# A projection kernel whose stores are waited for slot by slot, with two token tiles taken in turn at the border of its halves

## The chip, the cores and the metric

One Trainium2 chip, one of its cores. The metric is the device time of one execution in microseconds, the median of three runs. The core has five engines that run their own instruction queues and wait for each other by semaphores: TensorE (PE, matmuls and turns of 128x128 blocks by an identity), VectorE (DVE), ScalarE (ACT), GpSimd (POOL) and SyncE (SP, which issues DMAs here).

## The reference

One transformer layer for 2048 tokens of 1024 numbers: three kinds of attention, then a convolutional gated feed-forward. Only its first line of work matters here, the projection:

```
h = rmsnorm(x, g_mix_pre)          # x 2048 x 1024
z = h @ w_in                       # split into the queries, keys, values and gates of all heads
...
mix = concat(o_a, o_b, o_c) @ w_out
x = x + rmsnorm(mix, g_mix_post)
f = conv_glu_ffn(rmsnorm(x, g_ffn_pre), w_up, conv_w, conv_b, w_down)
out = x + rmsnorm(f, g_ffn_post)
```

## The kernel before, in words

`project` (lines 118 to 1120) runs before compression, attention and feed-forward. Every matmul is done three times, on a rounded upper part and a rest of each operand ("hi" and "lo"), and the large products by a 7-product scheme of Strassen's kind on 2x2 blocks.

The tokens are done in two halves of 8 tiles of 128 tokens. In each half first the **token tiles** t: ACT takes the root of a tile's mean square (`root`, L487 and L489), DVE scales it (`normalise`, L762 and L764), PE turns it into PSUM (`turn_x`, L983), ACT copies the upper parts out (`upper_b`, L506 or L510; `take_first`, L532), DVE writes the rests (`lower_b`, L780 or L784), and PE multiplies the tile with the value weights in two parts of 24 matmuls, `direct(t, 0)` and `direct(t, 1)` (L1014). These weights come in 8 chunks (`load_wv`, `upper_wv` L495 on ACT, `lower_wv` L769 on DVE or L687 on POOL), anew in each half. For tiles 4 to 7 of a half sums for the 7 products are made too: two by DVE (`sums_t`, L797 and L799), two by POOL (L702, L703), their upper parts by ACT (`upper_t`, L541) and the rests by DVE (`lower_t`, L806).

Then come the half's 14 **items** g, a block pair of w_z each (one single block at each end of the list): ACT and DVE split the raw weights (`upper_a` L557, `lower_a` L819; POOL makes four sums, `sums_a`, L716 to L721), PE does 7 products of 12 matmuls (`product`, L1056; 4 in a single), and their results go through four 512-wide output slots, st_hi and st_lo: `take_c11` (ACT, L601), `add_p7` (DVE, L851), `take` (DVE, L873), `upper_z` (ACT, L613), `lower_z` (DVE, L840); SP stores each slot (`store_item`). Product 5 of an item waits for its `add_p7`, product 6 for `take(g, 3)`. Kinds of items differ in how they leave: "split" as rows, "folded" with many small pieces, "wide" and "four" turned again by PE and stored as values.

Orders of work are written out by hand, per engine, at the end of each engine's block. At the border of the halves the last item of the first half runs beside the first two token tiles of the second: turns of tiles 8 and 9 stand between its products, and SP loads the value weights again.

## Time and profile before

| | |
|---|---|
| median of three runs | 3210.82 us (3207.73 to 3210.88) |
| profiled execution, its own time | 3208.35 us |
| its span, first to last instruction | 3206.6 us |
| PE busy | 3072.8 us, 96% of the span |
| DVE, ACT, POOL busy | 2058.5, 1472.7, 1212.9 us |
| granted TensorE clock in 210 to 212, 276 to 278, 374.7 to 377 us | 1.00, 0.50, 0.50 |
| DMA engines, q1 | 40.7% of 16 engines' span |

PE is busy in nearly all of the span, so the time is PE's work and the stretches in which PE stands. A row of a timeline gives the start in the span, the length in us, the engine and line, output and inputs, and in brackets how long the engine had been idle and what released it. A stretch of equal instructions is one row, with xcount. The length of a PE row runs to the end of its last matmul, so it overlaps the next row a little.

### The profile page before, as it was taken

Reading aid. Unit: us, or ns where it says so; the run is one execution under the profiler, and the core shown is the slowest. Engines: PE = TensorE matmul, PEld = TensorE weight load, DVE = VectorE, ACT = ScalarE, POOL = GpSimd, SP = SyncE. Lnnn points to the kernel's source line nnn. Section 1 sums busy time; section 2 is a strip of 40 time slices with the busy share of each in tenths; the row PEclk is TensorE's granted clock in tenths of the full one; section 3 lists DMA queues with packets and bytes.
Section 4 is the critical chain, followed back from the end, with each engine's and each line's share of the span. In section 5 each row is a group of like instructions: output and inputs, shape, how many; then the busy total and the mean of one; then the engine's idle time right before and its main releaser. Section 6 shows DMA issues by size and latency. Waiting matters only on the chain. (4 is left out here: it accounts for less than half of the span.)

```text
span 3206.6 us, 44802 instructions
## 1 busy us (share of the span) xinstructions
PE 3072.8 (96%) x16122; PEld 2503.0 (78%) x16122; DVE 2058.5 (64%) x3930; ACT 1472.7 (46%) x2657; POOL 1212.9 (38%) x845
## 2 busy tenths in 40 slices
PE   8999899999898999999989989999999999999998
PEld 7888788878776776666668878888888788888887
DVE  5565465546767887777754577777646477777443
ACT  5332443226666876666643354444434244444332
POOL 2443244320000014443120088888300598885010
PEclk9999999999999999999999999999999999999999
DMA  4454645458778843442224532222465322222553
GB/s 139 146 179 132 180 131 173 136 155 211 190 187 200 205 103 81 106 107 62 83 73 126 165 105 79 92 80 79 158 210 200 108 79 86 79 92 101 186 200 105
DMA packets 262538, 425.57 MB, mean 133 GB/s; under 512 B 126800, under 2 KB 162896, under 8 KB 250320
## 3 DMA queue, kind: packets, MB, share of 16 engines
q1 hardware_dynamic: 252752, 385.28, 40.7%
q0 software_dynamic: 9568, 37.43, 3.7%
q8 instruction: 131, 2.15, 0.3%
q14 instruction: 87, 0.71, 0.1%
HBM read 304.19 MB, written 126.84 MB: 134 GB/s over the span
## 5 line engine op out<-in xcount | busy, mean ns | idle before, releaser
L1056 PE MATMUL z_banks<-ops,z_area 128*128 128x512 f32 x1720 | 438.2, 393 | 18.0 <-DVE z_st_lo L851 11.5
L3120 PE MATMUL f_banks<-f_wt 128*128 128x512 f32 x1776 | 406.1, 389 | 0.0
L1056 PEld LDWEIGHTS z_banks<-ops,z_area 128*128 128x128 f32 x1720 | 323.9, 189 | 88.2 <-issue 14.2
L3120 PEld LDWEIGHTS f_banks<-f_wt 128*128 128x128 f32 x1776 | 333.3, 188 | 69.2
L2509 POOL TENSOR_TENSOR f_wt<-f_wt_f,f_wt 128x1024 fp32r<-128x1024 f32 x132 | 320.0, 2448 | 60.2 <-ACT f_wt L2637 59.3
L1991 ACT ACTIVATE w_small<-w_small,a_stats 128x128 f32<-128x128 f32 (+3 forms) x510 | 257.2, 517 | 110.4 <-DVE a_stats L2077 82.0
L3091 PE MATMUL f_banks<-low,f_wt 128*128 128x512 f32 x704 | 274.7, 390 | 0.0
L2077 DVE CUSTOM_DVE_ANT_0 w_small<-a_s_ps,near 128x128 f32<-128x128 f32 (+2 forms) x456 | 165.7, 392 | 109.7 <-PE a_s_ps L1877 84.6
L2918 DVE SCALAR_TENSOR_TENSOR near<-w_small,vk,near 128x1024 f32<-128x1024 f32 x88 | 232.3, 2640 | 1.7
L1921 PE MATMUL a_ot_ps<-a_turned_w,vs 128*64 128x256 f32 (+3 forms) x1452 | 221.4, 428 | 0.0
L3091 PE MATMUL f_banks<-f_oo,f_wt 128*128 128x512 f32 x704 | 217.0, 389 | 2.1 <-issue 1.5
L1888 PE MATMUL a_t_ps<-idt,w_small 128*128 128x128 f32 x1092 | 214.2, 282 | 4.9 <-DVE a_turned_w L1980 2.6
L1980 ACT ACTIVATE a_turned_w<-a_t_ps 128x512 f32<-128x512 f32 (+3 forms) x255 | 137.3, 546 | 150.4 <-PE a_t_ps L1888 150.4
L2918 DVE SCALAR_TENSOR_TENSOR w_small<-w_small,vk 128x1024 f32<-128x1024 f32 x88 | 157.7, 1792 | 62.0 <-ACT w_small L2697 62.0
L2929 DVE TENSOR_TENSOR f_wt<-f_wt_f,f_wt 128x512 fp32r<-128x512 f32 x88 | 60.7, 690 | 206.0 <-ACT f_wt L2710 205.8
L3056 PE MATMUL f_banks<-f_wt,f_oo 128*128 128x512 f32 x768 | 179.4, 392 | 1.4 <-DVE f_wt L2472 1.4
L1921 PEld LDWEIGHTS a_ot_ps<-a_turned_w,vs 128*64 128x64 f32 x1452 | 106.2, 137 | 93.4 <-issue 76.3
L1980 DVE COPY a_turned_w<-a_t_ps 128x512 f32<-128x512 f32 (+3 forms) x255 | 158.7, 624 | 18.3 <-PE a_t_ps L1888 16.5
L1056 PE MATMUL z_banks<-low,z_area 128*128 128x512 f32 x560 | 169.1, 392 | 0.2 <-DVE z_st_lo L873 0.2
L2707 ACT ACTIVATE f_wt<-f_wt_f 128x1024 fp32r<-128x1024 f32 x74 | 78.4, 1059 | 196.7 <-DMA f_wt_f<-in_w_ffn 196.4
L2702 ACT ACTIVATE near<-near 128x1024 f32<-128x1024 f32 x44 | 46.8, 1064 | 265.2 <-DVE near L2918 265.2
L3056 PEld LDWEIGHTS f_banks<-f_wt,f_oo 128*128 128x128 f32 x768 | 142.8, 188 | 31.6 <-DVE f_wt L2472 2.7
(304 smaller groups left out, 7124.0 us busy)
## 6 DMA issues: line engine op xcount, KB each, us to landing
f_wt_f<-in_w_ffn SPq DMA_DIRECT2D x74, 512.0 KB, 4.0
z_area_f<-in_w_z SPq DMA_DIRECT2D x54, 512.0 KB, 5.3
low<-z_hi SPq DMA_DIRECT2D x48, 512.0 KB, 8.1
f_raw_f<-in_w_ffn SPq DMA_DIRECT2D x22, 1024.0 KB, 4.8
f_wt_f<-in_w_ffn SPq DMA_DIRECT2D x22, 1024.0 KB, 5.3
g_up<-near SPq DMA_DIRECT2D x44, 512.0 KB, 2.6
f_wt_f<-g_up SPq DMA_DIRECT2D x88, 256.0 KB, 4.3
low<-z_lo SPq DMA_DIRECT2D x39, 512.0 KB, 8.4
```

Source lines behind the costliest of these rows:

```text
L1056: last = pe.matmul(banks[:, bank, :], w[:, c * P:(c + 1) * P], rows[:, c * 512:(c + 1) * 512], start=(first and c == 0 and q == 0), stop=( ...
L1888: ins = pe.transpose(t_ps[:, b % TB, i, :], weights(n)[:, x * P:(x + 1) * P], idt[:])
L1921: ins = pe.matmul(ot_ps[lines, at:at + count * P], values, rows, start=(x == mine[0]), stop=(x == mine[-1]), skip_group_check=True)
L1980: ins = eng.activation(out, src, ACT.Copy) if e == 0 else eng.tensor_copy(out, src)
L1991: act.activation(weights(n), weights(n), ACT.Exp, bias=negm[:, n % 32:n % 32 + 1], scale=-1.0, accum_out=total).then_inc(weighed, 1)
L2077: dve.tensor_tensor_reduce(weights(n)[:, a:z], s_ps[:, c % SB, 0:z - a], table[:, at + a:at + z], -0.125, floor, ALU.add, ALU.min, low).th ...
L2509: pool.tensor_tensor(a_lo(n, first, count), src, a_hi(n, first, count).bitcast(F32), ALU.subtract)\
L2707: act.activation(hi, raw, ACT.Copy).then_inc(wdh_done, 1)
L2918: dve.scalar_tensor_tensor(out=acc[b], in0=u[:, b, i:HALF + i], scalar=cw[:, b, i, j:j + 1], in1=acc[b], op0=ALU.mult, op1=ALU.add).then_i ...
L3056: last = pe.matmul(mix[:, k, n * 512:(n + 1) * 512], oo[:, k, part, c, :], w_part(w, c)[:, n, :], start=(c == 0 and i == 0), stop=(c == DC ...
L3091: last = pe.matmul(banks[:, 4 * (n % 2) + bank, :], w[:, c * P:(c + 1) * P], rows[:, c * 512:(c + 1) * 512], start=(first and c == 0 and x ...
L3120: last = pe.matmul(banks[:, 2 * t + n, :], g[:, tok], w[:, n, :], start=(d == 0 and x == 0), stop=(d == NF - 1 and x == 2))
```

## The change

All edits but the last are in `project`.

- **Stores.** `wait_slots`, a wait for all four slots' earlier stores at the first write of an item, is replaced by `wait_slot`, for the slots that an instruction overwrites (more after "four" and "wide" items), at `take_c11`, `add_p7`, `take` and `upper_z`; `add_p7` after a wide item waits for PE's turns of it instead. The first memsets of a "four" or "wide" item wait for all slots. DVE does `add_p7` ahead of `lower_z(g, 0)`.
- **Token tiles 4 to 7.** DVE's `lower_t(t)` stands one tile later; that of the last tile after the first `lower_a` of the items; PE's wait for it moves from product 0 of the first item to product 1.
- **Border of the halves.** PE does direct(8, 0), direct(9, 0), the turn of tile 10, direct(8, 1), direct(9, 1); ACT and DVE do root and normalise of tile 10 within the last item; SP loads chunk 0 of the weights ahead of the store of slot 3.
- **The start.** The gain row is loaded ahead of the identity. `lower_b(0)` reads the turned banks themselves, so ACT takes weight chunks 7 and 4 before `take_first(0)`, which now waits for `lower_b(0)`. PE does 16 turns of the identity after the first turn of x.
- **Feed-forward.** In the first block of the second half DVE does `add_p5` ahead of `lower_b(1, 6)`.

```
@@ -289,3 +289,3 @@
             if n == 0:
-                eng.wait_ge(tl_done, 4 * half + 3)
+                eng.wait_ge(t34_done, 4 * half + 3)
             elif n == 1:
@@ -295,3 +295,8 @@
 
-        def wait_slots(eng, g):
+        def wait_stored(eng, g, slots):
+            for s in sorted(slots):
+                if stores_before(g, s):
+                    eng.wait_ge(stored[s], stores_before(g, s))
+
+        def wait_slot(eng, g, s):
 
@@ -301,5 +306,8 @@
                     eng.wait_ge(d_out[k], 64 * 2 * (half + 1))
-            for s in range(4):
-                if stores_before(g, s):
-                    eng.wait_ge(stored[s], stores_before(g, s))
+            slots = {s, s // 2 * 2}
+            if kind_of(g) == "folded":
+                slots.add(s // 2 * 2 + 1)
+            if any(kind_of(i) in ("four", "wide") for i in range(max(g - 2, 0), g)):
+                slots.add(max(s - 1, 0))
+            wait_stored(eng, g, slots)
 
@@ -403,7 +411,6 @@
                 elif kind == "wide":
-                    if s == 1:
-                        rows = slice(half * HD, (half + 1) * HD)
-                        for i, block in enumerate((q, p)):
-                            for m in range(4):
-                                store_values(g, m, block, rows, slice(4 * m, 4 * m + 4), 4 * i + m + 1)
+                    if s in (1, 2):
+                        rows, i = slice(half * HD, (half + 1) * HD), 2 - s
+                        for m in range(4):
+                            store_values(g, m, (q, p)[i], rows, slice(4 * m, 4 * m + 4), 4 * i + m + 1)
                 else:
@@ -412,4 +419,4 @@
             load_x(0)
-            sp.dma_start(idt[:], ident).then_inc(id_in, 16)
             sp.dma_start(g_row, g_pre.partition_broadcast(P)).then_inc(g_in, 16)
+            sp.dma_start(idt[:], ident).then_inc(id_in, 16)
             for c in CHUNKS[:3]:
@@ -457,5 +464,6 @@
                             load_x(t)
+                        load_wv(1, 0)
                     store_item(g, 3)
                     if last and half == 0:
-                        for c in CHUNKS[4:]:
+                        for c in CHUNKS[5:]:
                             load_wv(1, c)
@@ -475,6 +483,6 @@
                 act.wait_ge(x_in[k], 16 * (t // 2) + 16)
-                if t in (8, 9):
+                if t in (8, 9, 10):
                     act.wait_ge(p_done, p0(PER_HALF - 1))
                     squares = area_f[:, 4096:4608].bitcast(BF16)
-                elif t in (10, 11, 12):
+                elif t in (11, 12):
                     act.wait_ge(p_done, p0(PER_HALF - 1) + 6)
@@ -528,3 +536,3 @@
                 elif i == 0:
-                    pass
+                    act.wait_ge(bl_done, 1)
                 elif half and i == 2:
@@ -591,3 +599,3 @@
                 act.wait_ge(p_done, p0(g) + 3)
-                wait_slots(act, g)
+                wait_slot(act, g, 0)
                 bank = banks[:, 0, :]
@@ -608,2 +616,3 @@
                 act.wait_ge({3: c22_done, 2: c21_done}.get(s, c12_done), (g if s == 1 else pairs_before(g)) + 1)
+                wait_slot(act, g, s)
                 src = lo_slot(s).bitcast(F32)
@@ -619,5 +628,6 @@
             upper_b(0)
-            take_first(0)
-            for c in CHUNKS[2:5]:
+            for c in CHUNKS[2:4]:
                 upper_wv(0, c)
+            take_first(0)
+            upper_wv(0, CHUNKS[4])
             root(1)
@@ -632,3 +642,3 @@
                             take_first(t + 1)
-                    if t + 2 < t0 + 8:
+                    if t + 2 < t0 + 8 and t != 8:
                         root(t + 2)
@@ -671,2 +681,3 @@
                         upper_wv(1, 0)
+                        root(10)
                     upper_z(g, 2)
@@ -777,4 +788,6 @@
                     hi, lo = (tile.rearrange("p k (c n) -> p k c n", n=512)[:, :, :, cols(t)] for tile in (ops[:, 8:10, :], low[:, 0:2, :]))
-                    dve.wait_ge(ff_done, 4 * half + i + 1)
-                    first = first_f[:, i, :].rearrange("p (k c q) -> p k c q", k=2, q=P)
+                    first = bt.rearrange("p (k c) q -> p k c q", k=2)
+                    if t:
+                        dve.wait_ge(ff_done, 4 * half + i + 1)
+                        first = first_f[:, i, :].rearrange("p (k c q) -> p k c q", k=2, q=P)
                     dve.tensor_tensor(lo, first, hi.bitcast(F32), ALU.subtract)\
@@ -812,2 +825,4 @@
                 order = (PZ11, PZS1, PZS3).index(first)
+                if g % PER_HALF == 0 and first == PZ11:
+                    dve.wait_ge(t34_done, 4 * (g // PER_HALF) + 4)
                 dve.wait_ge(ah_done, total(g, 4, 1) + order + 1)
@@ -845,3 +860,6 @@
                 dve.wait_ge(p_done, p0(g) + 4)
-                wait_slots(dve, g)
+                if g and kind_of(g - 1) == "wide":
+                    dve.wait_ge(v_turned, turn_total(g - 1) + 4)
+                else:
+                    wait_slot(dve, g, 3)
                 dve.wait_ge(e2_done, pairs_before(g) + 1)
@@ -864,3 +882,4 @@
                     dve.wait_ge(e1_done, g + 1)
-                    wait_slots(dve, g)
+                if s < 3 or kind == "plain":
+                    wait_slot(dve, g, s)
                 out, left = lo_slot(s).bitcast(F32), lo_slot(s).bitcast(F32) if s == 3 else e
@@ -877,2 +896,3 @@
                 if kind_of(g) in ("four", "wide"):
+                    wait_stored(dve, g, range(4))
                     for i in range(4):
@@ -909,3 +929,3 @@
                             sums_t(t + 1)
-                    if t + 2 < t0 + 8:
+                    if t + 2 < t0 + 8 and t != 8:
                         normalise(t + 2)
@@ -913,4 +933,6 @@
                         lower_b12(t + 1)
-                        lower_t(t + 1)
+                    if t >= t0 + 4 and t < t0 + 7:
+                        lower_t(t)
                 lower_a(g0, PZ11)
+                lower_t(t0 + 7)
                 lower_a(g0, PZS1)
@@ -936,4 +958,4 @@
                         lower_wv(1, 5)
-                    lower_z(g, 0)
                     add_p7(g)
+                    lower_z(g, 0)
                     if not last:
@@ -955,2 +977,4 @@
                     take(g, 1)
+                    if last and half == 0:
+                        normalise(10)
                     if kind_of(g) == "four":
@@ -1027,3 +1051,3 @@
                     pe.wait_ge(al_done, total(g, 3, 1) + (1 if a in (PZ11, PZ12) else 2 if a in (PZS1, PZS2) else 3))
-                if n == 0 and i == 0:
+                if n == 0 and i == 1:
                     pe.wait_ge(tl_done, 4 * half + 4)
@@ -1091,7 +1115,14 @@
             turn_x(0)
+            keep_turning(pe, banks[:, 7, :], idt, 16)
             for half in range(2):
                 t0, g0 = 8 * half, PER_HALF * half
-                for t in range(t0, t0 + 8):
+                if half:
+                    direct(8, 0)
+                    direct(9, 0)
+                    turn_x(10)
+                    direct(8, 1)
+                    direct(9, 1)
+                for t in range(t0 + 2 * half, t0 + 8):
                     direct(t, 0)
-                    if t + 1 < t0 + 8 and t != 8:
+                    if t + 1 < t0 + 8:
                         turn_x(t + 1)
@@ -2989,5 +3020,7 @@
                     add_p7(n)
-                    if n % NF == 0:
-                        lower_b(hf, 6)
+                    if n == 0:
+                        lower_b(0, 6)
                     add_p5(n)
+                    if n == NF:
+                        lower_b(1, 6)
                     if n == 0:
```

DVE's order in the last token tiles of the first half and the first item. L788/L801 is `lower_b12`, L806/L819 `lower_t`, L784/L797 `lower_b`, L819/L834 `lower_a`. Before:

```order
L788 TENSOR_TENSOR z_area<-z_banks,z_area 128x512
L806 TENSOR_TENSOR ops<-ops_f,ops 128x16x128
L784 TENSOR_TENSOR low<-z_banks,low 128x4x128
L797 TENSOR_TENSOR ops_f<-z_banks,z_area_f 128x4x128
L799 TENSOR_TENSOR ops_f<-z_banks,ops_f 128x4x128
L788 TENSOR_TENSOR z_area<-z_banks,z_area 128x512
L806 TENSOR_TENSOR ops<-ops_f,ops 128x16x128
L819 TENSOR_TENSOR z_area<-z_area_f,z_area 128x1024 x3
```

Now:

```order
L797 TENSOR_TENSOR low<-z_banks,low 128x4x128
L810 TENSOR_TENSOR ops_f<-z_banks,z_area_f 128x4x128
L812 TENSOR_TENSOR ops_f<-z_banks,ops_f 128x4x128
L801 TENSOR_TENSOR z_area<-z_banks,z_area 128x512
L819 TENSOR_TENSOR ops<-ops_f,ops 128x16x128
L834 TENSOR_TENSOR z_area<-z_area_f,z_area 128x1024
L819 TENSOR_TENSOR ops<-ops_f,ops 128x16x128
L834 TENSOR_TENSOR z_area<-z_area_f,z_area 128x1024 x2
```

The long `lower_t` has moved behind the sums of the next tile, and the last one behind the first `lower_a`.

ACT's order at the border of the halves, from `take_first(9)` on. L495/L503 is `upper_wv`, L613/L622 `upper_z`, L487/L495 and L489/L497 `root` in the kernel before and in the changed one. Before:

```order
L532 ACTIVATE z_area_f<-z_banks 128x1024
L613 ACTIVATE z_st_hi<-z_st_lo 128x512
L495 ACTIVATE z_area<-z_area_f 128x658
L613 ACTIVATE z_st_hi<-z_st_lo 128x512
L495 ACTIVATE z_area<-z_area_f 128x658
L613 ACTIVATE z_st_hi<-z_st_lo 128x512
L495 ACTIVATE z_area<-z_area_f 128x658 x2
L487 ACTIVATE z_area_f,near<-z_area_f 128x1024
```

Now:

```order
L540 ACTIVATE z_area_f<-z_banks 128x1024
L622 ACTIVATE z_st_hi<-z_st_lo 128x512
L503 ACTIVATE z_area<-z_area_f 128x658
L495 ACTIVATE z_area_f,near<-z_area_f 128x1024
L497 ACTIVATE near<-near 128x1
L622 ACTIVATE z_st_hi<-z_st_lo 128x512
L503 ACTIVATE z_area<-z_area_f 128x658
L622 ACTIVATE z_st_hi<-z_st_lo 128x512
```

The root of tile 10 has moved from behind the last chunks of weights to between chunk 0 and `upper_z` of slot 2.

## Rows read from the trace of the kernel before

**Rows 1.** Who TensorE (PE) waited for, 0 to 1100 us: us in total, times, longest.
```profile
PE z_banks L1056 <- DVE z_st_lo L851: 11.5, 7, 2.9
PE z_banks L1056 <- DVE z_area L819: 6.5, 2, 3.6
PE z_banks L1014 <- DVE low L784: 5.1, 4, 1.3
```

**Rows 2.** Timeline of PE, the start: start, us, engine, line, operation [idle before <-releaser].
```profile
10.09 1.94 PE L983 MATMUL z_banks<-idt,z_area_f 128*128 128x128 f32 x8 [10.09 <-DVE z_area_f L764]
15.39 0.64 PE L1014 MATMUL z_banks<-z_area,ops 128*128 128x320 f32 x1 [3.36 <-DVE low L780]
20.63 1.04 PE L983 MATMUL z_banks<-idt,z_area_f 128*128 128x128 f32 x8
```

**Rows 3.** Timeline of DVE, the start.
```profile
14.11 1.23 DVE L780 TENSOR_TENSOR low<-z_area_f,ops 128x1024 fp32r<-128x1024 f32 x1 [3.18 <-ACT z_area_f L532]
17.52 2.17 DVE L764 SCALAR_TENSOR_TENSOR z_area_f<-z_area_f,near 128x1024 f32<-128x1024 f32 x1
```

**Rows 4.** Line 73 alone, the turns before the feed-forward: ns min/median/max, first to last.
```profile
L73 PE MATMUL f_banks<-idt x16: 272/273/421, 1649.3 to 1651.5; 128*128 128x128 f32 x16
```

**Rows 5.** Timeline of DVE and PE, token tile 6 of the first half.
```profile
64.30 2.29 DVE L806 TENSOR_TENSOR ops<-ops_f,ops 128x2048 fp32r<-128x2048 f32 x1 [2.58 <-ACT ops L541]
66.51 0.68 DVE L784 TENSOR_TENSOR low<-z_banks,low 128x512 fp32r<-128x512 f32 x1
67.25 3.90 PE L1014 MATMUL z_banks<-z_area,low 128*128 128x320 f32 x24 [1.22 <-DVE low L784]
```

**Rows 6.** Timeline of DVE, POOL, ACT and PE, from token tiles to items.
```profile
85.24 4.51 DVE L819 TENSOR_TENSOR z_area<-z_area_f,z_area 128x1024 fp32r<-128x1024 f32 x2
443.30 2.26 POOL L721 TENSOR_TENSOR z_area_f<-z_area_f 128x512 f32<-128x512 f32 x1
449.11 0.60 ACT L587 ACTIVATE kc_f<-z_banks 128x512 f32<-128x512 f32 x1 [0.99 <-PE z_banks L1056]
444.47 0.73 PE L1056 MATMUL z_banks<-ops,z_area 128*128 128x512 f32 x2 [3.58 <-DVE z_area L819]
```

**Rows 7.** Timeline of ACT, SP and PE, the first folded item's stores and the item after.
```profile
208.22 0.60 ACT L601 ACTIVATE z_st_hi<-z_banks 128x512 fp32r<-128x512 f32 x1 [6.38 <-DMA z_lo<-z_st_lo]
195.80 2.35 SPq L364 DMA_DIRECT2D z_lo<-z_st_lo  x1
210.28 2.96 PE L1056 MATMUL z_banks<-ops,z_area 128*128 128x512 f32 x12 [1.38 <-DVE z_st_lo L851]
```

**Rows 8.** Timeline of SP, ACT and PE, the item after the first wide one.
```profile
255.41 15.10 SPq L389 DMA_DIRECT2D v_heads<-z_st_hi  x16
272.10 0.60 ACT L601 ACTIVATE z_st_hi<-z_banks 128x512 fp32r<-128x512 f32 x1 [11.92 <-DMA v_heads<-z_st_hi]
274.16 4.59 PE L1056 MATMUL z_banks<-ops,z_area 128*128 128x512 f32 x12 [2.90 <-DVE z_st_lo L851]
```

**Rows 9.** Timeline of PE, SP, ACT and DVE, border of the halves.
```profile
364.71 0.31 PE L1014 MATMUL z_banks<-z_area,ops 128*128 128x320 f32 x1
374.74 0.64 PE L1014 MATMUL z_banks<-z_area,ops 128*128 128x320 f32 x1 [6.22 <-POOL z_area L687]
385.04 1.03 PE L983 MATMUL z_banks<-idt,z_area_f 128*128 128x128 f32 x8
359.30 0.98 SPq L316 DMA_DIRECT2D z_area_f<-in_x  x2
365.46 0.63 ACT L613 ACTIVATE z_st_hi<-z_st_lo 128x512 fp32r<-128x512 f32 x1
377.69 1.04 ACT L487 ACTIVATE z_area_f<-z_area_f 128x1024 bf16<-128x1024 f32 x1
375.15 0.68 DVE L873 TENSOR_TENSOR z_st_lo<-z_banks,kc_f 128x512 f32<-128x512 f32 x1
```

**Rows 10.** Timeline of DVE, first block of the feed-forward's second half.
```profile
2550.52 2.29 DVE L2860 TENSOR_TENSOR low<-low_f,f_norms 128x2048 fp32r<-128x2048 f32 x1 [6.60 <-ACT f_norms L2634]
```

6 lines of the change are left out of this document (3 added, 3 removed).

## The prediction

> **What bounds the kernel now.** I read the page first: PE is busy in 96% of the span, and on the chain of work that ended last PE's matmuls have nearly all of the feed-forward. So time is won only where PE stands, or where its clock is low. The second view is PE's list of waits, which says how much there is and for whom: in the projection PE stood 11.5 us in seven places for `add_p7`, 6.5 us in two for the first `lower_a` of a half's items and 5.1 us in four for `lower_b` [rows 1]. Beside these stand single waits, at the start and at the border of the halves, which the third view, the timeline, shows [rows 2, 9]. The whole list has some 31 us without the start, all of it in the stretch that the change edits. PE takes its work in order and nothing after the projection has a date of its own that I could find, so a wait taken out there should move all that follows.
>
> The second thing that the timeline shows is the clock. Twelve matmuls of an item take 2.96 us, and 4.59 us behind the wide item's wait of 2.90 us [rows 7, 8]: the granted clock was at the lower of its two levels there (1.2 GHz, not 2.4), and that costs 1.6 us more. It did not fall behind a wait of 1.38 us [rows 7].
>
> **The start.** PE begins to turn tile 0 at 10.09, and each of the 8 turns takes twice what it does at 20.63 (1.94 us against 1.04 for the eight) [rows 2]. Then it stands until 15.39 for `lower_b(0)`, which ran at 14.11 for 1.23 us [rows 2, 3], and the first 24 matmuls need 5.24 us (15.39 to 20.63). At full clock they need about 3.7 (the 24 matmuls of one part take 3.90 us to the end of the last, whose tail overlaps what follows [rows 5]). The change takes a 1 us copy out from ahead of `lower_b(0)`, so that would end near 14.4, and puts 16 turns into the gap: by the turns of tile 0 these take 2.1 us at full and 3.9 us at half clock, so they end between 14.1 and 15.9. I take 15.3 for the first matmul, now at full clock, and 19.0 for the end of the part. But then tile 1 is late: its normalise starts at 17.52 and takes 2.17 us [rows 3], and it hangs on a root that still has three chunks of weights and the same copy ahead of it on ACT. The gain row's earlier issue may give some tenths. So the turn of tile 1 moves from 20.63 to about 19.7: a gain of 0.9 us, between a loss of 0.5 (clock not up, 15.9 + 5.2 = 21.1) and a gain of 1.4.
>
> Whether turns lift the clock decides this term's sign. The 16 turns ahead of the feed-forward show it: their median is 273 ns and their longest 421 [rows 4], so the clock rose while PE did nothing but turns. The Trainium skill (TensorE: Matmul & The Clock Gate, Part 4: PE-mode transpose) says the opposite: that full clock does not engage for transposes, since they don't count as PE activity in the same way. By that rule the term would be the loss of 0.5. The row differs, and I go by the row.
>
> **Token tiles 4 to 7.** In the last two tiles of each half `lower_t` takes 2.29 us of DVE just when `lower_b` of the next tile could run [rows 5]; `lower_b` comes at 66.51 and PE has waited 1.22 us for it. Moved one tile later, `lower_t` falls behind the sums and `lower_b12`, where DVE idles for 2.6 us waiting for ACT today [rows 5]. Per tile DVE has some 7.4 us of work (2.29, four or five steps of 0.68, a normalise of 2.2 [rows 3, 5]) against PE's 8.2 (two parts and a turn), and `lower_b` then ends some 2 us before PE needs it. I take all four waits, 5.1 us; 3.5 if a rest remains.
>
> **From tiles to items.** Here `lower_t(7)` stood ahead of the first `lower_a`, and the two `lower_a` from 85.24 took 4.51 us with POOL beside them [rows 6]. With the order turned round `lower_a` is done about 1 us before PE has finished the tiles, and `lower_t(7)` has the 2.7 us of product 0. In the first half, whose item 0 is a single block without sums, the wait of 2.95 us goes and the 1.6 us of low clock with it: 4.5. In the second half the first item is a pair. PE waited 3.58 us before 444.47, and product 0 ended at 449.1 where ACT copies its result [rows 6]. Product 1 needs `lower_a` of the sums, and POOL's fourth sum ended only at 445.56 [rows 6], 8.3 us after the last tile's first part (440.9, where the wait began, less 3.7). POOL starts no earlier than before in relation to PE. Product 0 would begin at 440.9 and end at 443.6, but product 1 can't begin before the sum's end plus one `lower_a` of 1.23 us, some 446. So **a new wait of about 2.4 us stands at product 1**, and product 1 comes 3 us earlier than 449.1. If the clock falls over it, 1.4. I take 2.5; bounds 0.7 and 5.3.
>
> **The items.** After a folded item `take_c11` runs when its small pieces have landed, at 208.22, and `lower_z` and `add_p7` queue behind it [rows 7]. Now `add_p7` comes first and waits for slots 2 and 3 alone, issued from 195.80 on [rows 7], so landed long before, even if they took the 6 us of slot 0's. Product 5 starts without the 1.38 us. What is late next is `take(g, 3)`, behind `take_c11`, `lower_z` and a `lower_a` (0.60 + 0.69 + 1.06 on ACT + 1.23 + 0.69 after 208.22 gives 211.8 at the latest), and product 6 asks for it at 211.6. So of each wait I keep 0.2 back. After a wide item SP issues 16 stores from 255.41 to 270.5, and `take_c11` waited until 272.10 for the last [rows 8]. Now `add_p7` waits for PE's own turns, and `take_c11` for slot 0 alone, whose last stores are the ninth and tenth of sixteen; I estimate their landing near 268, with the last eight issued in the five us to 270.5 and 1.6 us from issue to landing, as for the last (270.5 to 272.10). Product 5 starts at 271.3 without a wait: 2.90 + 1.6 of low clock in the first half, 2.9 in the second, which I count without a low clock. With the three folded waits of 1.4 to 1.7 and one of 0.3 (all in the 11.5 us) I count 7.1 us in the first half and 4.6 in the second; at the worst 4.4 and 3.0, at the best 7.7 and 4.9. The 0.9 us in the last item of the first half hang on loads of weights, and stay.
>
> **The border.** From 364.71 PE does three parts (11.0 us at full clock), but the turn of tile 10 comes only at 385.04: 6.22 us are the wait for chunk 0, and about 3 are low clock behind it [rows 9]. Now chunk 0 is issued behind the two x loads, at 360.3 [rows 9], and not behind the store of slot 3. I estimate that it lands by 366, when the three have shared the queues for 6 us. PE ends direct(8, 0) at 368.4 and goes to direct(9, 0), which needs `take(13, 1)`, done on DVE at 375.8 today [rows 9]. That stands behind a chain: ACT is free at 366.1, chunk 0 takes 0.7 (658 elements, where the 1024 of a square take 1.04), the root of tile 10, queued ahead of `upper_z`, some 1.5 (1.04 for the square [rows 9], and an estimate of 0.45 for the two short steps), then `upper_z` 0.63, `lower_z` 0.69, `take` 0.69: near 370.5. So PE waits about 2.1 us, does direct(9, 0), the turn and both second parts until 382.3, and waits about 0.7 us more for tile 10's `lower_b`, since ACT takes tile 8's result out first. Direct(10, 0) begins near 383.0 and began at 389.5 (385.04, a turn and one part). Gain 6.5; 3 if the clock falls or the load is late, 9 without the waits.
>
> **The feed-forward.** `lower_b(1, 6)` ran from 2550.52 for 2.29 us [rows 10], `add_p5` behind it, and product 6 needs both. Now `add_p5` is long done: 0.7 us, at least nothing.
>
> **The sum.** 0.9 + 5.1 + 4.5 + 2.5 + 7.1 + 4.6 + 6.5 + 0.7 = 31.9 us. The profiled execution took 3208.35 us, 1.75 more than its span, and lies 2.5 us under the median of the three runs, though within them. That gives 3176.5 from the profile and 3178.9 from the median; I take **3178**. All ends together would give 15 and 40 us, 3193 and 3169.
>
> **Rivals.**
> 1. *New waits in place of the old.* The tile-border and half-border terms have a wait left by my own working (2.4 and 2.1 us), with the clock's fall behind them. If both run to 4 us with low clock, each costs some 3.5 us more, and residues at the other places 3 more: 31.9 - 10 = 22, **3188**. For it: waits of 2.90 us brought the low clock. Against it: 1.38 did not. Chance 0.17.
> 2. *Own-slot waits buy nothing at folded items*, since `take_c11` still waits for the same stores, and `take(g, 3)` behind it holds product 6 for the whole time: 4 us less, **3182**. Against it: product 6 comes 2.7 us after product 5. Chance 0.08.
> 3. *Turns don't lift the clock*: 1.4 us less, **3179.5**. Against it stands [rows 4]. Chance 0.07. The skill's rule on transposes would have it so.
> 4. *A later stage keeps its own date* (weight copies on POOL's queue, loads of the compression), and half of the gain is given back: **3194**. For it only the DMA queue's 40%, against it that every load there is issued behind PE's own last products. Chance 0.05.
> 5. *Slower.* Direct(9, 0), moved ahead of direct(8, 1), stands for `take(13, 1)`, and with it `upper_z` behind chunk 0's load and the root. Each us that chunk 0 lands after 366.1 is a us of PE. The border itself breaks even at a landing near 372.6, 12 us after issue. To eat all the rest it would have to land another 25 us later, and 6.4 us more for a slower kernel: **3217** at a landing near 404. Chance 0.02.
>
> **How the numbers follow.** My forecast has 0.61. Its own range is 3172 to 3185. To the range I add rivals 1 to 3 and most of 4: 3169 to 3195. About 0.2% (6.4 us) is what a measurement of this kernel can tell from no change, and all cases but the slower one and part of the fourth gain more: faster 0.94, same 0.04, slower 0.02.
>
> **What would show it.** In PE's list of waits `add_p7` should fall from 11.5 us to under 2, `lower_b` of tiles 4 to 7 to nothing, the first `lower_a` from 6.5 to under 1 with a new entry for the sums' `lower_a` of about 2.4; at the border a wait of about 2 us for a `take` in place of 6.2 for POOL. Low clock should be gone behind the wide item and behind the first half's tiles. The forecast is wrong if the span after the projection changes by more than 3 us, or if the border's wait is longer than 4.

## The result, and the profile after

The changed kernel takes 3176.28 us (median of 4 runs, 3172.82 to 3176.96), the kernel before 3209.78 us (4 runs beside it, 3207.73 to 3210.88): ratio 0.9894, 95% interval 0.9877 to 0.9911, so 33.5 us or 1.1% faster. The profiled run took 3175.9 us with a span of 3174.1, against 3206.6. The forecast was 3178.

That agreement hides errors that cancel. The table counts by marks that both traces have: turns of a tile on PE, and ACT's copies of product 0 of an item (L587, now L595). "Again" is a second profile of the changed kernel (run e8 below).

| stretch, up to the mark | before | after | again | gain in the stretch | predicted |
|---|---|---|---|---|---|
| start, up to the turn of tile 4 | 45.09 | 41.55 | 41.81 | 3.5 / 3.3 | 0.9 |
| tiles 4 to 7 and first item, to item 1 | 102.86 | 91.57 | 91.83 | 7.75 / 7.75 | 7.05 |
| items of half 0, to its last item | 346.66 | 328.32 | 328.49 | 7.05 / 7.1 | 7.1 |
| border, to the turn of tile 11 | 393.18 | 368.69 | 369.88 | 6.15 / 5.1 | 6.5 |
| tiles and pair item of half 1, to its second item | 468.18 | 440.07 | 441.43 | 3.6 / 3.45 | 5.05 |
| items of half 1, to the last | 707.96 | 674.53 | 676.06 | 5.3 / 5.15 | 4.6 |
| all behind it, to the end of the span | 3206.6 | 3174.1 | 3174.6 | -0.9 / 0.1 | 0.7 |

(The 5.1 us for the tiles' waits are halved over the two halves.)

PE's list of waits after, from 0 to 1080 us, in us in total, times, longest, against [rows 1]:

```profile
PE z_banks L1080 <- DVE z_area L834: 3.2, 1, 3.2
PE z_banks L1038 <- DVE z_st_lo L892: 2.0, 1, 2.0
PE z_banks L1080 <- DVE z_st_lo L892: 2.0, 3, 1.3
...
PE z_banks L1038 <- DVE low L793: 0.6, 1, 0.6
```

The 11.5 us for `add_p7` and the 5.1 us for `lower_b` of tiles 4 to 7 have no entry any more. Left are 2.0 us in three places for `take` (L892), and three single waits, which the next timelines place.

The start, DVE and PE in order of time, against [rows 2, 3]:

```profile
6.32 0.16 DVE L773 RECIPROCAL near<-near 128x1 f32<-128x1 f32 x1 [5.46 <-ACT near L497]
7.95 1.94 PE L1007 MATMUL z_banks<-idt,z_area_f 128*128 128x128 f32 x8 [7.95 <-DVE z_area_f L775]
9.68 3.62 PE L73 MATMUL z_banks<-idt 128*128 128x128 f32 x16
10.98 1.23 DVE L793 TENSOR_TENSOR low<-z_banks,ops 128x1024 fp32r<-128x1024 f32 x1 [2.06 <-ACT ops L514]
12.95 0.53 PE L1038 MATMUL z_banks<-z_area,ops 128*128 128x320 f32 x1
...
15.51 1.28 DVE L775 SCALAR_TENSOR_TENSOR z_area_f<-z_area_f,near 128x1024 f32<-128x1024 f32 x1
16.84 1.09 PE L1007 MATMUL z_banks<-idt,z_area_f 128*128 128x128 f32 x8
```

The whole start stands 2.1 us earlier from its first turn on (7.95, not 10.09): normalise of tile 0 (RECIPROCAL, L773) waits for ACT's root and not for the gain row. `lower_b(0)` is done at 12.2, PE turns on until its first matmul at 12.95, and the part then takes 3.9 us where it took 5.24. Normalise of tile 1 (L775) takes 1.28 us where it took 2.17 [rows 3].

Items of half 0, after a folded item (first row) and after the wide one, against [rows 7, 8]:

```profile
200.61 2.96 PE L1080 MATMUL z_banks<-low,z_area 128*128 128x512 f32 x12 [0.28 <-DVE z_st_lo L892]
...
243.02 15.09 SPq L397 DMA_DIRECT2D v_heads<-z_st_hi  x16
253.27 8.32 PE L1080 MATMUL z_banks<-ops,z_area 128*128 128x512 f32 x36
255.82 0.60 ACT L609 ACTIVATE z_st_hi<-z_banks 128x512 fp32r<-128x512 f32 x1 [8.04 <-DMA v_heads<-z_st_hi]
```

ACT's `take_c11` still waits 8 us for a store, but PE runs 36 matmuls through that time without a stop, at 0.23 us each: no wait and no low clock.

The border, SP, ACT and PE, against [rows 9]:

```profile
342.07 0.43 SPq L329 DMA_DIRECT2D z_area_f<-in_w_v  x1
...
348.08 0.76 ACT L503 ACTIVATE z_area<-z_area_f 128x658 fp32r<-128x658 f32 x1 [0.21 <-DMA z_area_f<-in_w_v]
352.31 0.38 PE L1038 MATMUL z_banks<-z_area,ops 128*128 128x320 f32 x1 [2.05 <-DVE z_st_lo L892]
364.95 0.41 PE L1038 MATMUL z_banks<-z_area,ops 128*128 128x320 f32 x1 [0.56 <-DVE low L793]
368.69 1.04 PE L1007 MATMUL z_banks<-idt,z_area_f 128*128 128x128 f32 x8
```

Chunk 0 is taken 6 us after its issue, direct(9, 0) waits 2.05 us for `take(13, 1)` and direct(10, 0) 0.56 us for `lower_b`: the two waits that were forecast as 2.1 and 0.7.

From token tiles to the pair item of half 1, POOL, DVE and PE, against [rows 6]:

```profile
410.82 1.27 DVE L834 TENSOR_TENSOR z_area<-z_area_f,z_area 128x1024 fp32r<-128x1024 f32 x1 [1.04 <-ACT z_area L565]
411.09 2.15 POOL L729 TENSOR_TENSOR z_area_f<-z_area_f 128x512 f32<-128x512 f32 x1
412.01 3.37 DVE L819 TENSOR_TENSOR ops<-ops_f,ops 128x2048 fp32r<-128x2048 f32 x1
413.19 3.32 POOL L730 TENSOR_TENSOR z_area_f<-z_area_f 128x512 f32<-128x512 f32 x1
416.48 1.25 POOL L732 TENSOR_TENSOR z_area_f<-z_area_f 128x512 f32<-128x512 f32 x1
417.84 4.58 DVE L834 TENSOR_TENSOR z_area<-z_area_f,z_area 128x1024 fp32r<-128x1024 f32 x3 [2.45 <-POOL z_area_f L732]
419.12 5.05 PE L1080 MATMUL z_banks<-ops,z_area 128*128 128x512 f32 x14 [3.17 <-DVE z_area L834]
```

This is the new wait at product 1. POOL's third sum (L730) takes 3.32 us where its fourth, alone, takes 1.25, and the 14 matmuls behind the wait take 5.05 us where at full clock, by the 36 above, they take 3.2.

In the feed-forward `lower_b(1, 6)` now stands behind `add_p5` (2512.32) and runs from 2518.80 for the 2.29 us that it took [rows 10]:

```profile
2518.80 2.29 DVE L2891 TENSOR_TENSOR low<-low_f,f_norms 128x2048 fp32r<-128x2048 f32 x1 [5.79 <-ACT f_norms L2665]
```

PE's wait for product 6 there, before and after, got 0.66 us shorter, where 0.7 was predicted:

```profile
2553.56 1.19 PE L3091 MATMUL f_banks<-f_norms,f_wt 128*128 128x512 f32 x2 [6.52 <-DVE w_small L2886]
```

```profile
2521.20 1.19 PE L3124 MATMUL f_banks<-f_norms,f_wt 128*128 128x512 f32 x2 [5.86 <-issue]
```

Behind the projection nothing was edited but this, and yet the gain of 33.4 us at its end was 30.2 once the attention had begun, and 32.5 at the end of the span. Of the 3.2 us lost, 1.5 went in the compression, where three waits of PE are longer. Two of them, before and after (the third is 0.33 us and was 0.17):

```profile
721.50 4.56 PE L73 MATMUL c_vc_ps<-idt 128*128 128x128 f32 x40 [1.13 <-PEq L130]
729.37 1.24 PE L1251 MATMUL c_hid<-c_x_lo,ops 128*128 128x260 f32 x8 [0.98 <-DVE c_x_lo L1300]
```

```profile
688.68 4.56 PE L73 MATMUL c_vc_ps<-idt 128*128 128x128 f32 x40 [1.74 <-PEq L130]
697.24 1.24 PE L1282 MATMUL c_hid<-c_x_lo,ops 128*128 128x260 f32 x8 [1.69 <-DVE c_x_lo L1331]
```

The other 1.7 us went at the start of the attention (from its first matmul to ACT's third copy of `a_ot` 18.7 us, and 17.0 before). The same 28 us around the change from the compression to the attention, of before and of after (busy us and counts of PE, PEld, DVE, ACT, POOL, then the granted clock, DMA share and GB/s):

```profile
749.00:777.00 28.00, 23.75 (x134) 18.96 (x133) 15.55 (x74) 15.30 (x42) 1.80 (x1) 0.82 0.80 189
```

```profile
716.00:744.00 28.00, 23.91 (x124) 19.91 (x123) 13.46 (x63) 13.22 (x34) 1.80 (x1) 0.70 0.80 186
```

A mean of 0.82 over 28 us is 10 us at the lower clock, 0.70 is 17 us: 7 us more at half speed can cost 3.4 us at most, and cost no more than the 1.7, since PE also waits for other engines in that stretch. Neither loss is shown to come from the change: e8, the same kernel, has 1.12 and 1.25 us for those two waits.

### The profile page after: what moved, and what is told of

Same layout as the page of the kernel before. It is cut to its first block and busy times, and to the rows that moved or that the text cites. A ratio compares the mean times of both kernels' runs of the same rounds, so it can differ in the third digit from the quotient of the medians.

```text
span 3174.1 us, 44910 instructions
## 1 busy us (share of the span) xinstructions
PE 3066.0 (97%) x16138; PEld 2501.5 (79%) x16138; DVE 2058.5 (65%) x3930; ACT 1472.0 (46%) x2657; POOL 1211.7 (38%) x845
## 3 DMA queue, kind: packets, MB, share of 16 engines
q1 hardware_dynamic: 252752, 385.28, 41.4%
```

## The experiments

Marks are those of the table. Where one whole time is given, it is of one execution.

**e1: the gain row behind the identity again.**

```diff
-            sp.dma_start(g_row, g_pre.partition_broadcast(P)).then_inc(g_in, 16)
             sp.dma_start(idt[:], ident).then_inc(id_in, 16)
+            sp.dma_start(g_row, g_pre.partition_broadcast(P)).then_inc(g_in, 16)
```

> The changed kernel with one thing put back: the load of the identity is issued ahead of the load of the gain row again. The changed kernel's first turn starts at 7.95 us behind a normalise of tile 0 that waited for ACT's root (6.32), and the turn of tile 1 at 16.84. Theory A: the place in SP's order decides when the gain row is there, and 2.1 of the 3.5 us won at the start are this swap: normalise(0) waits for the gain row again and starts near 8.4, the first turn near 10.1, the turn of tile 1 near 18.9 (2.1 later), and every later mark of the projection is 2.1 us later. Rival B: in the run of the changed kernel the row merely landed early: normalise(0) still at 6.3, first turn 7.95, turn of tile 1 at 16.8 (within 0.3). Whole time by A about 3178, by B about 3176.

Timeline of DVE in this run:

```profile
8.90 0.16 DVE L773 RECIPROCAL near<-near 128x1 f32<-128x1 f32 x1 [8.04 <-DMA near<-in_g_mix_pre]
```

First turn at 10.53, turn of tile 1 at 19.42, each 2.58 us later than in the first profile; item 1 at 94.14, 2.57 later, half a us more than theory A expected. Theory A holds for the marks up to the border; there the clock falls, and at the last item this run is 3.6 us behind. The whole time was 3176.0 all the same, since the part behind the projection ran 3.5 us shorter (2496.1 from the last item's mark to the end of the span, not 2499.6).

**e6: the kernel before with the gain row first.** The same two lines, the other way round, in the kernel before.

> The kernel before with one thing of the change alone: the gain row is loaded ahead of the identity. Before, normalise(0) started at 8.46 behind the gain row, the first turn at 10.09, the turn of tile 1 at 20.63. Theory A: normalise(0) starts at 6.3 behind ACT's root, first turn 7.95, the turn of tile 1 at 18.5 (2.1 earlier), so that the split from the turned banks and the turns of the identity are worth the other 1.4 to 1.7 of the 3.79 us. Rival B: the row lands no earlier or the identity becomes the wait: first turn at 9.5 to 10.1 and the turn of tile 1 within 0.5 of 20.63; the whole start gain is then owed to the split and the turns.

Normalise of tile 0 at 6.01, first turn at 7.64, turn of tile 1 at 18.47: theory A. Whole time 3203.8 us, the kernel before beside it 3203.2. At the end of the projection 1.0 of the 2.2 us is left. Most of the rest went in half 1 behind its wide item, a place that the edit doesn't touch. PE there, in the kernel before and in this one:

```profile
620.73 2.96 PE L1056 MATMUL z_banks<-ops,z_area 128*128 128x512 f32 x12 [2.88 <-DVE z_st_lo L851]
```

```profile
618.32 4.30 PE L1056 MATMUL z_banks<-ops,z_area 128*128 128x512 f32 x12 [2.89 <-DVE z_st_lo L851]
```

The same wait to 0.01 us, once with the clock's fall behind it and once without: 1.34 us.

**e2: no turns of the identity at the start.**

```diff
             turn_x(0)
-            keep_turning(pe, banks[:, 7, :], idt, 16)
```

> The changed kernel without the 16 turns of the identity behind the first turn (nothing is lost from the output). With them TensorE is busy 9.68 to 12.95 us and the first direct part runs at the full granted clock from 13.3 on (24 matmuls of 320 and 338 columns in 3.9 us), and the turn of tile 1 is at 16.84, which is also when normalise(1) is done (16.79). Theory A: the turns are what lifted the clock: without them the part starts up to 0.7 us earlier (12.24, when lower_b(0) is done) but its matmuls run at the lower of the two clocks for its first 3 us, so the turn of tile 1 comes at 17.2 to 18.0, 0.4 to 1.2 us later. Rival B: turns of the identity do nothing for the clock, the part runs as fast without them: it starts at 12.2, ends at 16.1, and the turn of tile 1 waits for normalise(1) until 16.8, as before: difference 0 at every later mark.

PE in this run:

```profile
11.96 0.64 PE L1038 MATMUL z_banks<-z_area,ops 128*128 128x320 f32 x1 [2.37 <-DVE low L793]
...
17.08 1.03 PE L1007 MATMUL z_banks<-idt,z_area_f 128*128 128x128 f32 x8
```

The part starts 1.0 us earlier and takes 5.1 us, not 3.9: up to 15.0 its matmuls come every 0.27 us, then every 0.15. Without turns the clock is low, so theory A has the mechanism; but the turn of tile 1 is 0.24 us later (0.5 counted from the first turn), under the 0.4 to 1.2 expected, and by tile 2 (25.27 against 25.23) next to nothing is left of it, or 0.3 counted from the first turn. Whole time 3174.1 us. That the first part is slow without the turns and fast with them speaks against the Trainium skill (TensorE: Matmul & The Clock Gate, Part 4: PE-mode transpose), by which turns don't engage the full clock.

**e3: own-slot waits alone, in the kernel before.** The functions `wait_stored` and `wait_slot` with their calls, `add_p7` ahead of `lower_z`, and the wide item's stores in two lots, as in the diff of the change.

> The kernel before with only the own-slot waits (each copy, sum and split waits for the stores of its own slots, the sum of product 7's bank stands ahead of the split of slot 0, and a wide item's values go out in two lots). Theory A: the waits at product 6 and at the items behind wide ones are what the stores cost: product-0 copies of half 0's items are 7.1 us earlier by item 13 than before, those of half 1's items 5 more, 12 us at the end of the projection (range 10.5 to 14), and the whole time falls by about the same, less or more by where the low clock falls behind the projection (3196 to 3201). Rival B: the same waits come back behind another store or behind the split of slot 0, since the slots of one bank pair still go out in one order: under 6 us at the end of the projection.

Last item of half 0 at 340.37 (6.3 us earlier, 7.0 counted from the turn of tile 1, which came 0.7 late), end of the projection at 696.89, 11.1 earlier, whole time 3196.4 against 3208.0: theory A.

**e4: the splits of the T sums alone.**

```diff
-                        lower_t(t + 1)
+                    if t >= t0 + 4 and t < t0 + 7:
+                        lower_t(t)
                 lower_a(g0, PZ11)
+                lower_t(t0 + 7)
```

> The kernel before with only the moves of the splits of the T sums: each split stands one tile later in DVE's order, that of the half's last tile behind the split of the first item's first block, and product 1 instead of product 0 of a half waits for them. Theory A: in half 0 this gives all that the changed kernel won between tile 4 and the first item (7.7 us at product 0's copy of item 0), in half 1 3.6 us again with a new wait of about 3 us at product 1 behind the split of the first item's sums, 11 us at the end of the projection (9.5 to 13). Rival B: the wait at product 1 in half 1 is not due to this move but to the earlier start that the border gives (the raw block lands late for it): here, with the border as before, product 1 waits under 1.5 us and half 1 gives 5 us, 12.8 together.

From the turn of tile 1 to item 0 it is 7.76 us shorter than before; from the turn of tile 11 to the second item of half 1, 3.56 (71.44, not 75.00); end of the projection 11.7 earlier, whole time 3200.0 against 3208.0. PE's waits in this run:

```profile
PE z_banks L1060 <- DVE z_area L821: 3.2, 1, 3.2
```

So the wait at product 1 belongs to this move and not to the border's earlier start. Theory A.

**e5: the border alone.** PE's order of parts, the load of chunk 0, and the root and normalise of tile 10.

> The kernel before with only the edits at the border of the halves: parts of tiles 8 and 9 in turn, tile 10 normalised and turned between them, chunk 0 of half 1 loaded ahead of the store of slot 3, root and normalise of tile 10 in the last item. Marks: end of the last item of half 0 and the turn of tile 11, which was at 393.18 before, 365.5 from product 0 of the last item. Theory A: the border's gain stands by itself: from product 0 of the last item of half 0 to the turn of tile 11 it is 6.2 us shorter (5.5 to 7.0), at every mark behind it the kernel is that much earlier, and whole time falls by 6 us to about 3203. Rival B: the border gains only where the stores' waits in the last item are gone too, since chunk 0 still waits on SP behind the item's stores and ACT's copies still wait for all slots: the stretch is 1 to 3 us shorter and the rest of the gain is missing.

From product 0 of the last item to the turn of tile 11: 41.48 us, not 46.52, so it gains 5.0 us, under theory A's 5.5 to 7.0 and well over rival B's 1 to 3. The waits are nearly those of the whole change, but behind the first of them the clock fell, as in e8:

```profile
369.37 0.55 PE L1018 MATMUL z_banks<-z_area,ops 128*128 128x320 f32 x1 [2.27 <-DVE z_st_lo L875]
383.37 0.41 PE L1018 MATMUL z_banks<-z_area,ops 128*128 128x320 f32 x1 [0.40 <-DVE low L782]
```

Whole time 3200.7 against 3203.2. Theory A's 6 us of whole time did not come. At the end of the projection 3.5 us are left: as in e6, the stretch across the wide item of half 1 grew by 1.4.

**e8: the changed kernel again, and e7: the fourth sum ahead of the third,** on one chip.

```diff
-                pool.tensor_tensor(s3, raw[:, 0], raw[:, 2], ALU.subtract).then_inc(s_done, 1)
                 pool.wait_ge(s_done, done + 2)
                 pool.tensor_tensor(s4, raw[:, 1], s2, ALU.subtract).then_inc(s_done, 1)
+                pool.tensor_tensor(s3, raw[:, 0], raw[:, 2], ALU.subtract).then_inc(s_done, 1)
...
-                    dve.wait_ge(s_done, 4 * pairs_before(g) + 4)
+                    dve.wait_ge(s_done, 4 * pairs_before(g) + 3)
```

> The changed kernel once more, as the measure for the run beside it. Theory A (place of each instruction sets the marks up to the end of the projection): every mark of the projection within 0.3 us of the first profile, turn of tile 1 at 16.8, wait at product 1 of half 1's first item 3.2, end of the projection at 684; between the end of the projection and the start of attention the low clock takes 3 us again, if it hangs on the shift. Rival B: marks and low clock vary from run to run by several us: the end of the projection or the stretch behind it differs by over 1.5 us.

> The changed kernel with one more edit: in each pair item POOL makes the fourth sum ahead of the third, and DVE's split of the first two sums waits for three sums done and not four (the third is first read by the other split). Theory A: the wait of 3.17 us at product 1 of half 1's first item, and the 5 us at the lower clock behind it, are POOL's chain of four sums beside DVE's two splits of T sums: with the fourth sum third in line, DVE's split of the first two starts at 415.5 to 416.5 and not 417.84, product 1 waits 0.7 to 2.0 us, the low clock behind it goes or shrinks, and product 0's copy of the next item is 1.3 to 4.5 us earlier; whole time 1.5 to 4.5 us under that of the changed kernel. Rival B: DVE itself holds it (its two splits of T sums end at 415.4 and the split then takes its turn only when the sums that share its port are through): the fourth sum takes 3.3 us there in the third's place, the split starts at 417 or later and the wait stays over 2.4; no difference of the whole times above 1 us.

e8 took 3177.03 us (3174.3 to 3180.0; 0.9902 of before, 0.9887 to 0.9917). Its marks agree to 0.3 us up to the border, where it loses 1.0, so theory A's 0.3 for all marks fell; at the last item it is 1.53 us later, just over rival B's 1.5. The waits there are alike (2.07 and 0.40); what differs is the clock. Windows of the first profile and of e8:

```profile
348.00:360.00 12.00, 9.95 (x68) 9.69 (x68) 7.44 (x10) 5.26 (x9) 3.03 (x2) 1.00 0.68 217
```

```profile
348.00:360.00 12.00, 9.93 (x58) 9.66 (x57) 6.99 (x10) 5.31 (x9) 2.85 (x2) 0.86 0.68 217
```

e7 took 3172.53 us, and its wait at product 1 was still 2.93 us. POOL and DVE:

```profile
414.42 3.20 POOL L731 TENSOR_TENSOR z_area_f<-z_area_f 128x512 f32<-128x512 f32 x1
...
417.73 3.46 DVE L834 TENSOR_TENSOR z_area<-z_area_f,z_area 128x1024 fp32r<-128x1024 f32 x2 [1.24 <-POOL z_area_f L731]
```

The other sum now takes the 3.2 us: whichever stands third meets DVE's split of 2048 elements (413.12 to 416.49) and ends 1.1 us after it, as if it had begun only then. The wait is rival B's, by a mechanism between the two: DVE does hold the sum, by running beside it. Rival B's "no difference of the whole times above 1 us" did not hold: the medians differ by 4.5 us and the two profiled executions by 2.4, of which 0.55 are there at the end of the projection and 1.9 come behind it, in code that is the same in both. That these 1.9 are not the edit's fits the spread behind the projection (see below), but no run here shows it.

**e9: the four sums on DVE** (pair item at the head of half 1 only). `sums_first(0)` makes the first two, `(1)` the fourth, `(2)` the third.

```diff
+                if half:
+                    sums_first(0)
                 lower_a(g0, PZ11)
+                if half:
+                    sums_first(1)
                 lower_t(t0 + 7)
                 lower_a(g0, PZS1)
+                if half:
+                    sums_first(2)
```

> The changed kernel, but the four sums of half 1's first pair item are made by DVE and not by POOL (two ahead of its split of the first block, the fourth behind that, the third last). Marks: from the turn of tile 15 to product 0's copy of the next item (38.8 to 39.0 us in two profiles of the changed kernel), and the wait at product 1 of the first item (3.2 and 3.3). Theory A: POOL's sums stand still while DVE's split of 2048 elements beside them runs (3.2 to 3.3 us for a sum of 1.3 in two orders of the sums), and that is the wait: on DVE the four sums take 0.69 each, the split of T sums runs 2.5 and not 3.37, the split of the first two sums ends at about 417.0 on the scale of the first profile (419.1 there), so product 1 waits 0.7 to 1.5 us and the stretch is 1.7 to 2.4 us shorter, 3.4 to 4.1 if the low clock behind the wait goes too. Rival B: DVE's own queue is the bound: 2.8 us of sums more on it put the split of the first block and the splits behind it as much later, product 0 waits instead and the stretch is within 0.7 of 38.8.

DVE and PE:

```profile
410.72 0.68 DVE L846 TENSOR_TENSOR z_area_f<-z_area_f 128x512 f32<-128x512 f32 x1
...
413.78 2.29 DVE L822 TENSOR_TENSOR ops<-ops_f,ops 128x2048 fp32r<-128x2048 f32 x1
...
415.98 1.22 DVE L837 TENSOR_TENSOR z_area<-z_area_f,z_area 128x1024 fp32r<-128x1024 f32 x1
...
417.25 3.01 PE L1105 MATMUL z_banks<-ops,z_area 128*128 128x512 f32 x12 [0.28 <-DVE z_area L837]
```

With no sum beside it the split takes 2.29 us, not 3.37, and product 1 waits 0.28, with 0.7 more a product later. The stretch from the turn of tile 15 to the next item's copy is 35.62 us, not 38.80 and 38.98, and the matmuls run at full clock: 3.2 and 3.4 us shorter, theory A with the low clock gone, at or just under its 3.4 to 4.1. Whole time 3171.91 us (3167.9 to 3174.7).

**e10: turns of the identity in the two waits,** 18 ahead of direct(9, 0), 26 ahead of product 1.

```diff
                     direct(8, 0)
+                    keep_turning(pe, turned_tile(10).rearrange("p c q -> p (c q)"), idt, 18)
                     direct(9, 0)
...
+                        if g == PER_HALF and i == 1:
+                            keep_turning(pe, banks[:, 1, :], idt, 26)
                         product(g, i)
```

> The changed kernel with turns of the identity put into two of its waits: 18 ahead of tile 9's first part at the border of the halves (a wait of 2.0 to 2.3 us) and 26 ahead of product 1 of half 1's first item (3.2 us). No wait goes by this. Theory A: a wait of TensorE costs twice, by itself and by the lower clock behind it (records of 3.4 us at 0.5 behind both waits in three of four profiles, behind the second alone in the first): with the waits filled both low stretches are gone from the record, the turn of tile 11 comes 1.0 to 1.7 us earlier than the 369.8 of the repeated profile and the stretch from the turn of tile 15 to product 0's copy of the next item is 1.0 to 1.8 us under 38.8. Rival B: turns of the identity do not hold the clock, as they hardly mattered at the start (0.3 us there): both low stretches stay and the stretches are as before, or up to 0.5 us longer by turns that run past the end of the wait.

PE at product 1, and windows at the border and there:

```profile
415.53 3.00 PE L73 MATMUL z_banks<-idt 128*128 128x128 f32 x26
...
418.88 3.48 PE L1080 MATMUL z_banks<-ops,z_area 128*128 128x512 f32 x14 [0.35 <-DVE z_area L834]
```

```profile
348.00:360.00 12.00, 11.81 (x86) 11.56 (x85) 6.93 (x10) 5.29 (x9) 2.77 (x2) 1.00 0.81 244
414.00:424.00 10.00, 9.65 (x56) 8.21 (x55) 6.20 (x5) 3.81 (x8) 8.23 (x5) 1.00 0.43 133
```

The 14 matmuls take 3.48 us, not 5.05; that stretch is 37.25 us (1.55 and 1.7 less), the turn of tile 11 comes at 368.46 (1.4 before e8's). Theory A. At the border this only makes sure of what the first profile had by chance: from the last item to the turn of tile 11 the three traces with these turns (e10, e11, e12) take 40.25 to 40.45 us; of the seven with the border's edits and without the turns, the first profile takes 40.37 and six, in which the clock falls there, 41.4 to 41.95. Whole time 3174.69 us (3171.0 to 3175.0).

**e11: e9 with the 18 turns at the border; e12: that, and 10 turns at the end of the compression** (one chip).

```diff
             last.then_inc(vc_done, 1)
+            keep_turning(pe, hid[:, 0, :], idt, 10)
```

> The changed kernel with both edits that paid in the two runs before: the four sums of half 1's first pair item on DVE, and 18 turns of the identity ahead of tile 9's first part at the border. Theory A: the two gains are of different places and add up: no low stretch of the granted clock between the first and the last product of the projection, the stretch from product 0's copy of half 0's last item to the turn of tile 11 at 40.4 us, that from the turn of tile 15 to product 0's copy of half 1's second item at 35.6, product 0's copy of the last item at 671.5 us and the whole time 3170 (3167 to 3173), 4 to 7 us under the changed kernel. Rival B: with the border shorter the raw block lands too late for DVE's sums, which then hold product 0: the second stretch is over 36.5 and the copy of the last item at 672.5 or later.

> The same with 10 more turns of the identity on TensorE behind the last product of the compression, where in all profiles but two a stretch at the lower clock begins (10 to 20 us of it before the attention is under way). Theory A: that stretch, too, comes from TensorE's waits just ahead of it (0.1 to 1.3 us each at the end of the compression and at the change of blocks): with part of them filled it shrinks from the 10.2 us of the two latest profiles to under 7, and the whole time is 1 to 3 us below the run beside this one. Rival B: what keeps the clock low there are the attention's own waits (2.8 us for DVE's statistics) and small matmuls: the low stretch stays at 10 us or more and the whole times agree within 1 us.

e11: 40.25 and 35.64 us for the two stretches, last item at 670.93, whole time 3172.60 us (3169.9 to 3172.7): the two gains add up. e12: 3169.18 us (3167.4 to 3170.7), ratio to before 0.9877 (0.9862 to 0.9892). Window of e12 at the start of the attention, where e11 has 0.82:

```profile
716.00:744.00 28.00, 22.59 (x160) 17.78 (x158) 18.51 (x88) 18.93 (x54) 1.80 (x1) 1.00 0.73 172
```

That is theory A's outcome, and more than it asked: no low clock in this window, and the part behind the last item's mark takes 2493.8 us, not 2496.9. That the turns did it is likely, not shown. For it: from the attention's first matmul to ACT's third copy of `a_ot` e12 takes 14.2 us, and the eight traces of the changed kernel and its variants without these turns 16.9 to 18.7. Against it: e5, without them, has the full clock there too and takes 14.5, and the four times of e12 overlap those of e11. All four runs of e12 lie under all eight of the changed kernel (3172.8 to 3180.0), so the three edits together beat both kernels.

## Why the prediction was right, and where its steps failed

**The start was mis-sized: 3.5 us, not 0.9.** The step that failed is "the gain row's earlier issue may give some tenths". It gives 2.2 (e6) to 2.6 us (e1), because normalise of tile 0 waited for that row alone; the weights behind the two loads were there earlier as well (ACT takes the first at 7.29, and at 9.30 before). I had taken tile 1 as the next to be late, at 19.7; but with the row early, ACT's whole chain moved, the root of tile 1 from 15.82 to 13.80, and tile 1 was there at 16.8 when PE was. The split from the turned banks, with ACT's new order, gives some 1.1 of the rest (e2: 9.4 us from first turn to tile 1 without turns, 10.5 before). 0.9 of that is normalise of tile 1, for which I had kept the 2.17 us: POOL's split of weights ran beside it before (15.37 to 20.91) and pauses beside it now (15.48 to 16.64), and it takes 1.28. The turns lift the clock, as [rows 4] had it, but are worth 0.0 to 0.3 us two tiles on; so rival 3 would have cost that and not 1.4.

**Tiles 4 to 7 and the first item:** right, 0.7 too little (7.75 for 7.05); e4 alone reproduces it.

**The pair item's new wait** was foreseen with its place and cause, and mis-sized by a slip: the sum's end, 445.56, plus 1.23 is 446.8, and I wrote "some 446". With 446.8 the wait is 3.2 us, the 3.17 measured. The low clock behind it, which I had only in the bounds, took the rest: 3.6 us, not 5.05. e9 shows that it goes when the sums are taken off POOL, and the durations show why: POOL's sum and DVE's split hold each other up. The Trainium skill (SBUF — State Buffer, Who interferes with whom) states that: a DVE instruction with two inputs in SBUF contends with GpSimd's reads, as the two share a port pair. The traces agree, 3.32 and 3.37 us together, 1.25 and 2.29 alone. By the rows the two engines take turns: DVE's split of the first block ends at 412.09, POOL's second sum 1.15 us later, DVE's split of the T sums 2.14 us after that, and POOL's third sum 1.13 us after that, each about its time alone.

**The items:** right, 7.05 for 7.1 and 5.3 for 4.6 (e3 alone: 11.1 for 11.7). The last of the wide item's stores that `take_c11` needs, estimated to land 12.6 us after the first was issued, let it go after 12.8. The five terms listed for `take(g, 3)` add up to 212.5 and not to 211.8; 211.8 is right, as `lower_z` runs beside ACT's 1.06. Rival 2 fell: behind the first folded item 0.28 us is left of 1.38.

**The border:** the chain through chunk 0, the root and `take(13, 1)` was right to 0.1 us in both waits. The gain is 6.15 us where the clock holds and 4.6 to 5.1 in the six traces where it falls; I had priced that fall at 3.5, it costs 1.0 to 1.6.

**The feed-forward:** right, 0.66 us for 0.7.

**Behind the projection** the step "a wait taken out there should move all that follows" holds only to a few us. From the last item's mark to the end of the span the eight traces with the new feed-forward, e12 apart, took 2495.8 to 2500.2 us and the five with the old one 2494.5 to 2501.9, though nothing else differs there; e12 took 2493.8. Rival 4 did not happen as told: what was given back is far from half, 1.7 us of it went beside the low clock and 1.5 to waits in the compression. What made those waits longer stays open.

So 2.6 us too little at the start, and 0.7 each at tiles 4 to 7 and at the items of half 1, stood against 1.45 too much at the pair item, 0.35 at the border and 1.6 behind the projection, and the sum came out at 32.5 for 31.9: the mechanisms were right but for the start and for what lies behind the projection, and that the total is so close is luck. The ends that the prediction states term by term add up to 18.6 and 38.6 us (with 4.5 for the first item, which has none), and not to 15 and 40.

## What to carry to other kernels

Price the wait that a removed wait uncovers with the chain's own numbers, and add the clock: in these traces a stop of 2 to 3 us on TensorE can cost 1.0 to 1.6 us more behind it, and cheap turns of the identity in the stop save that. Ask of each small load at the start who waits for it alone. Judge edits of a few us by marks in the trace, not by whole times, which here differ by 4 to 7 us behind the last place that was edited.

## What the hardware showed that I had not expected

- Two loads exchanged in one queue moved the gain row's user by over 2 us, though their issues are 0.47 us apart: the gain row was there for normalise at 6.0 (e6) when issued at 1.19, and at 8.46 (before) and 8.90 (e1) when issued at 1.66, behind 64 KB of identity.
- The same wait of 2.88 and 2.89 us was followed by 2.96 us for 12 matmuls in one run and 4.30 in another: the clock behind a wait is no fixed price.
- A POOL sum of 1.25 us takes 3.2 to 3.3 beside a DVE split of 2048 elements with two inputs in SBUF, and that split 3.37 and not 2.29; at the start a normalise takes 2.17 us beside POOL's weight split and 1.28 without it.
